# Expert rows of a PEER layer fetched as two 4 KB transfers instead of one of 8 KB

**Trace summary.** How to read it: one execution, slowest core, us unless ns; L and a number is a source line. 1 busy time by engine, 2 the same in 40 slices (tenths; PEclk the granted TensorE clock), 3 DMA queues, 4 the chain that set the end, 5 groups by cost and what they waited for, 6 DMA issues and landing times.

```text
span 1734.3 us, 15575 instructions
## 1 busy us (share of the span) xinstructions
PE 1528.3 (88%) x5474; PEld 730.9 (42%) x5474; DVE 749.8 (43%) x1807; ACT 500.7 (29%) x1283; POOL 289.9 (17%) x268
## 2 busy tenths in 40 slices
PE   7999997796469896797999797799999999999998
PEld 3444453463134541333443333343344444455443
DVE  3653157866785566556425446532312100031101
ACT  3311224332432233314344134433412110122210
POOL 1000003324443333323112212221000000000000
PEclk9999998898579988897999998899999999999999
DMA  9555437999999999999999999999876677855774
GB/s 352 209 183 194 170 110 279 420 420 421 421 386 422 421 421 421 419 421 422 405 422 420 421 421 421 421 421 421 350 302 261 242 292 279 313 215 225 289 296 187
DMA packets 93869, 586.83 MB, mean 338 GB/s; under 512 B 6960, under 2 KB 6960, under 8 KB 28128
## 3 DMA queue, kind: packets, MB, share of 16 engines
q1 hardware_dynamic: 55632, 311.94, 46.0%
q0 software_dynamic: 37584, 270.75, 37.8%
q10 hardware_dynamic: 576, 3.15, 0.5%
HBM read 584.76 MB, written 1.05 MB: 338 GB/s over the span
## 4 chain that ended last, share of the span: by engine, by line
PE 70%; DMA 18%; DVE 6%; issue 3%; ACT 2%; SPq 1%; POOL 0%; POOLq 0%; DVEq 0%; ACTq 0%
PE bank L982 35%; DMA arena<-in_peer_rows,pidx 10%; PE bank L1060 7%; PE bank L682 7%; DMA ring<-in_weights 6%; PE bank L1140 5%; PE bank L760 2%; PE bank L947 2%; PE bank L989 2%; DVE arena L2084 2%; PE bank L958 2%; PE bank L737 2%; DMA ring<-in_w_mod 1%; DMA spare<-in_peer_rows,pidx 1%; PE bank L1042 1%
## 5 line engine op out<-in xcount | busy, mean ns | idle before, releaser
L1613 POOL DMA_INDIRECT arena<-in_peer_rows,pidx x227 | 252.0, 1110 | 588.8 <-PE bank L1140 535.4
L2084 DVE SCALAR_TENSOR_TENSOR arena<-arena,ring 128x1024 f32<-128x1024 f32 x227 | 273.4, 1223 | 112.7 <-DMA arena<-in_peer_rows,pidx 110.6
L982 PE MATMUL bank<-ring,arena 128*128 128x512 f32 x736 | 319.4, 593 | 0.0
L982 PE MATMUL bank<-ring,hT_all 128*128 128x512 f32 x544 | 246.1, 608 | 14.8 <-issue 10.5
L1140 PE MATMUL bank<-arena,keep 128*32 128x512 f32 x908 | 160.2, 705 | 105.7 <-ACT keep L1571 105.7
L982 PEld LDWEIGHTS bank<-ring,arena 128*128 128x128 f32 x736 | 138.5, 190 | 168.8 <-issue 168.7
L982 PEld LDWEIGHTS bank<-ring,hT_all 128*128 128x128 f32 x544 | 103.6, 195 | 151.0 <-issue 141.9
L1558 ACT ACTIVATE pf<-pf 128x2 f32<-128x2 f32 x128 | 25.9, 202 | 402.8 <-DVE arena L2084 367.7
L2205 DVE TENSOR_TENSOR x_all<-x_all,bank 128x512 f32<-128x512 f32 x40 | 27.5, 687 | 208.3 <-PE bank L1060 113.9
L1140 PEld LDWEIGHTS bank<-arena,keep 128*32 128x32 f32 x908 | 21.5, 115 | 176.1 <-ACT keep L1571 138.9
L682 PE MATMUL bank<-ring,hT_all 128*128 128x512 f32 x192 | 86.9, 609 | 1.5 <-DVE hT_all L1690 1.5
(11 more groups left out here) (377 smaller groups left out, 1696.7 us busy)
## 6 DMA issues: line engine op xcount, KB each, us to landing
ring<-in_weights SPq DMA_DIRECT2D x122, 2048.0 KB
ring<-in_w_mod SPq DMA_DIRECT2D x12, 2048.0 KB
ring<-in_w_in SPq DMA_DIRECT2D x6, 2048.0 KB
ring<-in_weights SPq DMA_DIRECT2D x8, 1024.0 KB
ring<-in_weights SPq DMA_DIRECT2D x8, 512.0 KB
arena<-in_peer_rows,pidx POOLq DMA_INDIRECT x227, 15.4
mem_all<-in_b_mod POOLq DMA_DIRECT2D x3, 512.0 KB, 10.9
hT_all<-in_xT ACTq DMA_DIRECT2D x1, 1024.0 KB, 7.8
```

Source lines behind the costliest of these rows:

```text
L982: m = mm(b[:, :], src[:, k], slot8[w][:, k], start=(k == 0), stop=(k == KC - 1))
L1613: nc.gpsimd.indirect_dma_start(out=row_in[n % SLOTS], out_offset=None, in_=a["peer_rows"], in_offset=bass.IndirectOffsetOnAxis(ap=pidx[:, ...
L2084: stt(uslot[n % SLOTS], uslot[n % SLOTS], 1.0, h2g[n % 4], ALU.mult, ALU.mult, accum_out=pact2[:, 16 * (g % 2) + k:16 * (g % 2) + k + 1]). ...
```

**Starting point.**

- median of 3 runs: 1736.1 us (1735.23 to 1738.25)
- the profiled execution's own time: 1736.14 us
- its span in the trace: 1734.3 us
- busy PE, DVE, ACT, POOL: 1528.3, 749.8, 500.7, 289.9 us
- bytes moved by DMA: 586.83 MB, mean 338 GB/s
- first and last issue of expert rows: 269.8 and 1227.6 us
- issue of a pick to its landing, median: 15.4 us
- chain that ended last: PE 70%, DMA 18%, DVE 6%, issue 3%

**Reference program.**

```python
experts = jnp.take_along_axis(cand_idx, pos, axis=-1)
gate = jax.nn.softmax(best, axis=-1).astype(hb.dtype)
u = expert_u[experts]
vsel = expert_v[experts]
act = jax.nn.gelu(jnp.einsum('thkd,td->thk', u, hb), approximate=False)
return jnp.einsum('thk,thkd->td', gate * act, vsel)
```

**Patch.** The table of joined rows becomes two tables, and each pick two indirect transfers, u first and then v, with a semaphore each. VectorE's dot product goes on waiting for `rows_in`, which now counts u alone; TensorE waits for `v_in` ahead of the sums of a pair. Slots, their number and the wait for a free slot stay as they are.

```diff
-        rows_in = [sem(f"rows_in_slot{i}") for i in range(SLOTS)]
+        rows_in = [sem(f"u_in_slot{i}") for i in range(SLOTS)]
+        v_in = [sem(f"v_in_slot{i}") for i in range(SLOTS)]
...
                 pe.wait_ge(sem("diag_ready"), n0 + 2)
+                for n in (n0, n0 + 1):
+                    pe.wait_ge(v_in[n % SLOTS], 16 * (n // SLOTS + 1))
                 for b in range(2):
...
-                nc.gpsimd.indirect_dma_start(out=row_in[n % SLOTS], out_offset=None, in_=a["peer_rows"],
-                                             in_offset=bass.IndirectOffsetOnAxis(ap=pidx[:, c:c + 1], axis=0)
-                                             ).then_inc(rows_in[n % SLOTS], 16)
+                for half, done in ((0, rows_in), (1, v_in)):
+                    nc.gpsimd.indirect_dma_start(out=(uslot, vslot)[half][n % SLOTS], out_offset=None, in_=a[("peer_u", "peer_v")[half]],
+                                                 in_offset=bass.IndirectOffsetOnAxis(ap=pidx[:, c:c + 1], axis=0)
+                                                 ).then_inc(done[n % SLOTS], 16)
...
-    tables["peer_rows"] = np.concatenate([np.asarray(tables.pop("peer_u"))[0], np.asarray(tables.pop("peer_v"))[0]], axis=1)
+    for name in ("peer_u", "peer_v"):
+        tables[name] = np.asarray(tables[name])[0]
```

**After the run.** Change in run time: +1.6%.

The changed kernel takes 1763.4 us (median of 4 runs, 1762.3 to 1765.15) against 1736.3 us before: 27 us slower, ratio 1.0155, 95% interval 1.0142 to 1.0167. The profiled execution has a span of 1762.2 us, where the one before had 1734.3.

The account below looks back on a forecast made before the run. The prediction took the DMA engines to bound the kernel from about 303 to 1214 us, with PE the bound after the rows. Its sum was 1736.1 + 16 - 5 = 1747, rounded down to 1745 us, range 1727 to 1772.

Parts of the forecast that it names:

- 5 us back from earlier dot products: Dot products starting on the u half can fill two rate holes (386 and 405 GB/s): 3.6 us and 1.6 us, together 5.
- Full engines set the end of the stretch: From about 303 to 1214 us, full DMA engines end the stretch when its bytes are through, whoever is served first.
- 8 ns for each packet more, 16 us in all: Row loads while engines are full: 32,768 more packets at 8 ns fixed cost over 16 engines, 16 us on the path.
- A call is GpSimd's time, off the path: 256 more descriptor calls on GpSimd at 0.94 us each; POOL is busy 46 to 58 us of 200, so off the path.

**Why the prediction was wrong.**

The forecast was 1745 us, 9 us slower: 16 us more for smaller packets, 5 us back from earlier dot products, and 2 us rounded off. Measured were 1763.4 us, 27 us slower. Direction and bottleneck held; the size did not.

The main cause: the DMA engines are full while rows and weights stream, and 32,768 row packets of 4 KB more, with 256 calls more, cost the gather's queue 28 us of engine time for the same bytes. Of these, 25 us are the row packets and 2.4 us the small packets of the calls. From the first row transfer to the last sum 407 MB moved in both kernels, at 416 GB/s before and 406 after: 978.7 us became 1002.9. TensorE was busy some 808 us there in both.

**Full engines set the end of the stretch: held.** The kernel went slower by the rate, and with the weights alone cut into 4 KB runs, rows and calls untouched, it also took 1750.3 us instead of 1736.8.

**8 ns for each packet more, 16 us in all: this step failed.** It is the term that was mis-sized. With the dot products made to wait for v again, so that the cost is left without the early start, the changed kernel took 1767.6 us: 31 us over before (27 to 33), where the prediction had 16. By the packets' own times an 8 KB row packet took 315.5 ns and a 4 KB one 163.9 ns, which is 12 ns for each packet more and 25 us of engine time. With the weights in smaller runs and the rows whole, 4 KB weight packets took 164 ns and 2 KB ones 88 ns beside the rows, again 12 ns for each packet more. The 8 ns came from two rates, 392 GB/s of early 2 KB loads and 421 GB/s of 8 KB rows, read as if the engines were busy to a share of 1.00 in both. The trace shows shares of 1.05 and 1.01 in these two stretches. By their own times a 2 KB packet there took 88 ns, where the prediction had 84, and an 8 KB row packet 315.5 ns, where it had 311. With these the same sum gives (4 x 88 - 315.5)/3 = 12 ns and 25 us.

**A call is GpSimd's time, off the path: in part wrong.** GpSimd did have room, but each call also puts 16 small packets on the full DMA engines, which the prediction put at nothing. At 9 ns each they are the 2.4 us above. A call can cost more: with a second call of 16 rows of 256 B beside each whole-row pick, the kernel took 12.7 us more. There the small packets took 7 us of engine time, and the 8 KB row packets ran at 318 ns instead of 316, another 6 us, for a reason that stays open. The change shows no such slowing: its 4 KB packets took as long as those of the weights without any second call. The two runs meant to free the call from the packets carried other costs: two calls of 64 rows of 8 KB took 2321.9 us, and a call with its rows skipped still put 8,192 packets on the queue.

**5 us back from earlier dot products: not shown.** Between the changed kernel with its dot products waiting for v, 1767.6 us, and without, 1763.4, lie 4 us by the medians, with overlapping intervals; anything from nothing to 7 us fits. The holes in the rate did not close: the slice that held 386 GB/s near 500 us holds 398, but one of 390 opened near 720 us. VectorE waited 154 us for rows instead of 111.

**The end of the rows, not in the sum.** In the last 35 us before the last sum the engines moved 344 GB/s in the mean, and the last u rows took 29 us to land, which costs some 5 us. The same end stands with the dot products waiting for v, and not with the small second call; its cause stays open.

The sum as measured: the first row transfer started 2.4 us later, the stretch up to the last sum took 24.2 us more, and the rest 1.3 us. The 24 us are some 18 by the lower rate up to 1240 us and some 5 at the end of the rows. The 18 us are less than the engine time of the packets, for packets overlapped a little more: the shares of the two queues add to 102% where they added to 101%, and 1% of 937 us is 9 us. In the six other runs the first row transfer starts between 269.0 and 271.2 us, before the change at 269.8 and with it at 272.2; that the 2.4 us belong to the change is not shown.

The Trainium skill, "DMA: Bandwidth & Descriptors", section "Specifications", puts the least size for line rate at 512 B; by that the change would have cost nothing, some 1736 us. The traces disagree where the engines are full: 419 GB/s with 8 KB rows, 410 with 4 KB rows. The same page's "Rules for kernel authors" says to coalesce many small transfers into one large one; the 27 us agree with its direction, at a size far above the 64 KB that it names (each transfer here is 512 KB).

**What to carry to other kernels.**

Ask first whether the DMA engines are full (share 1.0 on a flat rate). If so, a transfer split to start its consumer earlier has little to win by overlap, and its packets and calls are paid at the end of the program: here about 12 ns of an engine for a packet more and 9 ns for each of the 16 small packets of a call. A price worked out from rates needs the share of busy DMA beside each rate; shares of 1.05 and 1.01 taken as 1.00 made 8 ns of 12. Compare bytes times rate over the same piece of work in both traces; it tells at once whether a loss is the transfer's or the schedule's.

**What was not expected of the hardware.**

One line fits packets of three sizes on two queues: 316 ns for 8 KB, 164 for 4 KB and 88 for 2 KB are 12 ns plus 304 ns for each 8 KB. Indirect transfers of 64 partitions, two for a pick and both of the same 64 rows, moved the same bytes in 1043 us of engine time instead of 656 us, at a rate of 268 GB/s from 303 to 1214 us instead of 419; the weights' 8 KB packets beside them took 514 ns instead of 316. Rows skipped by a bound still left packets on the queue: 8,192 more, where 4,096 belong to the completions. Cutting the weights into 2 KB runs opened holes down to 349 GB/s in slices of a stretch that had run at 419 to 422.
